# A hybrid trunk layer on eight cores: all-token tiles in pairs, own-token units behind them, and the low parts of the weights on VectorE

**Trace summary.** One profiled execution on the slowest core, in us unless ns is written; L12 is line 12 of the kernel. 1 busy time (PEld: TensorE's weight loads), 2 busy tenths in 40 slices (PEclk: granted clock), 3 DMA queues, 4 the chain that ended last, 5 costly groups with the idle time before them and its releaser, 6 DMA issues.

```text
span 513.6 us, 6883 instructions; the slowest of 8 cores (509.8 to 513.6 us)
## 1 busy us (share of the span) xinstructions
PE 485.8 (95%) x2508; PEld 300.2 (58%) x2508; DVE 273.9 (53%) x497; ACT 217.2 (42%) x371; POOL 80.2 (16%) x53
## 2 busy tenths in 40 slices
PE   4899999999999999999999999999999999999982
PEld 2485556665766586587764665666788853333320
DVE  1756578458864543985448627576551146433212
ACT  3814365225323724763223336774754223422211
POOL 2122112323211130311203212113000000000000
PEclk9999999999999999999999999999999999999996
DMA  8997678877569866345889998999899899999991
GB/s 211 340 338 242 205 220 248 250 215 210 173 198 259 242 196 197 105 150 146 249 241 281 334 298 243 280 344 341 263 307 339 273 259 310 331 343 304 336 328 34
DMA packets 39730, 130.78 MB, mean 255 GB/s; under 512 B 4305, under 2 KB 8657, under 8 KB 39442
## 3 DMA queue, kind: packets, MB, share of 16 engines
q1 hardware_dynamic: 35008, 125.36, 78.6%
q10 hardware_dynamic: 4690, 4.99, 3.6%
HBM read 130.07 MB, written 0.26 MB: 254 GB/s over the span
## 4 chain that ended last, share of the span: by engine, by line
PE 83%; DMA 7%; DVE 4%; ACT 3%; issue 1%; SPq 1%; DVEq 0%; ACTq 0%
PE bank L609 33%; PE bank L694 32%; DMA raw<-in_stream 4%; PE bank L622 4%; DMA h_tok<-in_x 3%; PE bank L702 2%; PE bank L807 2%; PE bank L828 2%; PE bank L862 1%; PE bank L845 1%; PE bank L818 1%; PE bank L821 1%; PE bank L830 1%; PE bank L768 1%; DVE cv L1290 1%
## 5 line engine op out<-in xcount | busy, mean ns | idle before, releaser
L577 POOL TENSOR_TENSOR w_lo<-raw,w_hi 128x1024 fp32r<-128x1024 f32 x31 | 77.2, 2493 | 271.7 <-ACT w_hi L903 271.7
L609 PE MATMUL bank<-h_hi,w_hi 128*128 128x512 f32 (+1 forms) x264 | 105.2, 399 | 1.4 <-issue 1.4
L609 PE MATMUL bank<-h_hi,w_lo 128*128 128x512 f32 (+1 forms) x264 | 101.4, 384 | 0.0
L609 PE MATMUL bank<-h_lo,w_hi 128*128 128x512 f32 (+1 forms) x264 | 101.4, 384 | 0.0
L971 ACT ACTIVATE btmp<-bank 64x512 f32<-64x512 f32 x51 | 29.8, 592 | 120.3 <-PE bank L694 119.7
L694 PE MATMUL bank<-raw,own_st 128*64 128x512 f32 (+1 forms) x288 | 73.8, 601 | 0.0
L1290 DVE SCALAR_TENSOR_TENSOR cv<-xpad,cols,cv 128x512 f32<-128x512 f32 x72 | 68.1, 945 | 2.5
L609 PEld LDWEIGHTS bank<-h_hi,w_hi 128*128 128x128 f32 x264 | 49.6, 188 | 27.9 <-issue 17.9
L609 PEld LDWEIGHTS bank<-h_hi,w_lo 128*128 128x128 f32 x264 | 49.6, 188 | 10.2
L609 PEld LDWEIGHTS bank<-h_lo,w_hi 128*128 128x128 f32 x264 | 49.7, 188 | 9.4 <-issue 0.5
L1288 DVE TENSOR_SCALAR cv<-xpad,cols 128x512 f32<-128x512 f32 x24 | 15.3, 639 | 69.0 <-ACT xpad L935 63.7
(11 more groups left out here) (266 smaller groups left out, 559.6 us busy)
## 6 DMA issues: line engine op xcount, KB each, us to landing
raw<-in_stream SPq DMA_DIRECT2D x234, 512.0 KB, 10.1
h_tok<-in_x SPq DMA_DIRECT2D x4, 512.0 KB, 9.9
xt<-in_x ACTq DMA_DIRECT2D x4, 512.0 KB, 8.6
memT<-in_memT ACTq DMA_DIRECT2D x1, 1024.0 KB, 10.6
mem<-in_mem ACTq DMA_DIRECT2D x1, 1024.0 KB, 9.5
q_tok<-in_x_own ACTq DMA_DIRECT2D x1, 256.0 KB, 10.4
zg<-in_post ACTq DMA_DIRECT2D x1, 256.0 KB, 11.8
zg<-in_fpost ACTq DMA_DIRECT2D x1, 256.0 KB, 9.5
```

The lines of the kernel that those rows point to most:

```text
L577: g.tensor_tensor(w_lo[SLOT[n]][:], raw[SLOT[n]][:], w_hi[ORDER[n] % HI_RING][:].bitcast(F32), ALU.subtract).then_inc(sem("lo_pool"), 1)
L609: last = mm(bank[use % 2][:, c], l[:, w], rr[:, k, c], start=k == 0 and j == 0, stop=k == KT - 1 and j == 2)
```

**Timings so far.**

- time, median of 3 runs: 515.56 us (515.45 to 517.11)
- profiled execution, its own time: 515.47 us
- span of its slowest core (core 4): 513.6 us (others from 509.8)
- TensorE busy: 485.8 us, 95%
- VectorE busy: 273.9 us, 53%
- ScalarE busy: 217.2 us, 42%
- GpSimd busy: 80.2 us, 16%, of it low parts 77.2 us in 31 instructions
- DMA: 130.78 MB, 255 GB/s over the span
- granted TensorE clock: 0.992 of full speed

**Reference program.**

```python
def reference(x, mem, ...):                      # x (1, 512, 1024), float32
    h = rmsnorm(x, norm_mix_pre)
    hq, hf, hi, hog, sz, sxbc, sdt, xq, gate_logits = split(h @ w_in)
    y_hg = hgrn2_mixer(hq, hf, hi, hog, lb, hg_norm_w)        # gated linear recurrence, 8 heads
    y_ssm = mamba2_mixer(sz, sxbc, sdt, conv_w, conv_b, ...)  # causal conv (4 taps), silu, chunked scan, gated group norm
    y_xa = memory_cross_attention(xq, rmsnorm(mem, norm_mem), w_mem_kv)
    gates = sigmoid(gate_logits)
    merged = gates[0] * (y_hg @ w_br_hg) + gates[1] * (y_ssm @ w_br_ssm) + gates[2] * (y_xa @ w_br_xa)
    x = x + rmsnorm(merged @ w_out, norm_mix_post)
    g, u = split(rmsnorm(x, norm_ffn_pre) @ w_ffn_up)
    return x + rmsnorm((silu(g) * u) @ w_ffn_down, norm_ffn_post)
```

**Patch.** The steps from the fourth all-token tile to the second "f" tile are put into another order: two all-token tiles with at most small steps between them, then, behind most pairs, two own-token units. The transposes that need a unit's result ("qkT", "T") mostly follow the first tile of the next pair or a later one. Each "wk" unit stands behind a full unit. ScalarE may make high parts of slabs up to 12 ahead in the stream (6 before), still in a ring of three. VectorE makes all low parts, up to two tiles ahead of the one it is about to convolve, and GpSimd makes none. Two waits are added for the loads of the memory tokens, whose place moved.

```diff
--- before.py
+++ after.py
@@ -70,28 +70,18 @@
 
 STEPS = [("norm",), ("B", "C", 0), ("lb",), ("memTload",),
     ("A", "S", 0), ("A", "S", 1), ("dt",), ("dtT",), ("A", "S", 2), ("dtg",), ("B", "C", 1), ("dtd",),
-    ("A", "S", 3), ("T", "C", 0), ("B", "z", 0), ("dtc",), ("segin",), ("cconv",), ("A", "S", 4), ("dtL",), ("cact",), ("B", "z", 1),
-    ("A", "S", 5), ("sT", 0), ("B", "xq", 0), ("zsilu", 0), ("zsilu", 1),
-    ("A", "S", 6), ("sY", 0), ("B", "xq", 1),
-    ("A", "S", 7), ("sT", 1), ("T", "xq", 0), ("B", "z", 2),
-    ("A", "S", 8), ("sY", 1), ("B", "wk", 0), ("zsilu", 2),
-    ("A", "S", 9), ("qkT", 0), ("B", "wk", 1),
-    ("A", "S", 10), ("sT", 2), ("qkT", 1), ("B", "wk", 2),
-    ("A", "S", 11), ("sY", 2), ("B", "wk", 3), ("qkT", 2), ("memload",),
-    ("A", "S", 12), ("B", "z", 3), ("qkT", 3),
-    ("A", "S", 13), ("sT", 3), ("mst",), ("B", "gate", 4), ("zsilu", 3),
-    ("A", "S", 14), ("sY", 3), ("mss",), ("B", "gate", 5),
-    ("A", "S", 15), ("scores",), ("B", "gate", 2), ("pexp",),
-    ("A", "S", 16), ("sT", 4), ("gsig", 4), ("gsig", 5), ("gsig", 2), ("pnorm",),
-    ("A", "S", 17), ("sY", 4), ("pT",), ("B", "gate", 3), ("ssmq", 0), ("ssmn", 0),
-    ("A", "S", 18), ("pm", 0), ("pm", 1), ("gsig", 3),
-    ("A", "S", 19), ("sT", 5), ("B", "wv", 0),
-    ("A", "S", 20), ("sY", 5), ("B", "wv", 1), ("T", "ssm", 0),
-    ("A", "S", 21), ("xload", 0), ("xload", 1), ("T", "xa", 0), ("sT", 6), ("B", "brxa", 0),
-    ("A", "S", 22), ("xload", 2), ("xload", 3), ("sY", 6), ("merge", "brxa", 0), ("B", "brxa", 1), ("merge", "brxa", 1), ("B", "brssm", 0), ("merge", "brssm", 0),
-    ("A", "S", 23), ("csilu", 23), ("B", "brssm", 1), ("merge", "brssm", 1),
-    ("A", "f", 0), ("sT", 7), ("B", "q", 0),
-    ("A", "f", 1), ("sY", 7), ("hgA", 0), ("hgL", 0), ("B", "q", 1), ("hgB", 0), ("xhi", 0), ("qsilu",), ("hgE", 0), ("own", 0), ("hgC", 0),
+    ("A", "S", 3), ("T", "C", 0), ("B", "z", 0), ("dtc",), ("segin",), ("cconv",),
+    ("A", "S", 4), ("dtL",), ("cact",), ("A", "S", 5), ("sT", 0), ("B", "xq", 0), ("B", "xq", 1), ("zsilu", 0), ("sY", 0),
+    ("A", "S", 6), ("T", "xq", 0), ("A", "S", 7), ("sT", 1), ("B", "z", 1), ("B", "wk", 0), ("sY", 1),
+    ("A", "S", 8), ("qkT", 0), ("A", "S", 9), ("zsilu", 1), ("B", "z", 2), ("B", "wk", 1),
+    ("A", "S", 10), ("qkT", 1), ("A", "S", 11), ("sT", 2), ("B", "gate", 4), ("B", "wk", 2), ("zsilu", 2), ("sY", 2),
+    ("A", "S", 12), ("qkT", 2), ("A", "S", 13), ("sT", 3), ("B", "gate", 5), ("B", "wk", 3), ("memload",), ("sY", 3),
+    ("A", "S", 14), ("qkT", 3), ("mst",), ("A", "S", 15), ("scores",), ("mss",), ("B", "z", 3), ("B", "gate", 2), ("pexp",), ("gsig", 4), ("gsig", 5), ("gsig", 2), ("zsilu", 3),
+    ("A", "S", 16), ("pnorm",), ("A", "S", 17), ("sT", 4), ("pT",), ("B", "gate", 3), ("ssmq", 0), ("ssmn", 0), ("sY", 4), ("pm", 0), ("pm", 1), ("gsig", 3),
+    ("A", "S", 18), ("A", "S", 19), ("sT", 5), ("B", "wv", 0), ("B", "wv", 1), ("sY", 5),
+    ("A", "S", 20), ("T", "ssm", 0), ("xload", 0), ("xload", 1), ("T", "xa", 0), ("A", "S", 21), ("B", "brxa", 0), ("merge", "brxa", 0), ("B", "brxa", 1), ("merge", "brxa", 1),
+    ("A", "S", 22), ("xload", 2), ("xload", 3), ("A", "S", 23), ("sT", 6), ("B", "brssm", 0), ("merge", "brssm", 0), ("csilu", 23), ("B", "brssm", 1), ("merge", "brssm", 1), ("sY", 6),
+    ("A", "f", 0), ("A", "f", 1), ("sT", 7), ("B", "q", 0), ("hgA", 0), ("hgL", 0), ("B", "q", 1), ("sY", 7), ("hgB", 0), ("xhi", 0), ("qsilu",), ("hgE", 0), ("own", 0), ("hgC", 0),
     ("A", "f", 2), ("T", "q", 0), ("ownload",), ("own2", 0), ("B", "gate", 0), ("ssmq", 1),
     ("A", "f", 3), ("hgA", 1), ("hgL", 1), ("ssmn", 1), ("hgB", 1), ("hgE", 1), ("own", 1), ("hgC", 1), ("hgS", 0), ("B", "gate", 1), ("xhi", 1),
     ("gsig", 0), ("gsig", 1),
@@ -193,7 +183,7 @@
             _uses[_b] += 1
 
 HI_RING, RAW_RING = 3, 13
-AHEAD = 6
+AHEAD = 12
 
 
 def slabs_before(step):
@@ -254,8 +244,7 @@
 DIRECT = [n not in SPLIT for n in range(NSLABS)]
 ORDER = [sum(1 for m in SPLIT if m < n) for n in range(NSLABS)]
 HI_BEFORE = {n: SPLIT[i - HI_RING] for i, n in enumerate(SPLIT) if i >= HI_RING}
-LO_POOL = [n != FIRST_SLAB["S", 0] for n in range(NSLABS)]
-LO_COUNT = [sum(1 for m in SPLIT if m <= n and LO_POOL[m] == LO_POOL[n]) for n in range(NSLABS)]
+LO_COUNT = [sum(1 for m in SPLIT if m <= n) for n in range(NSLABS)]
 
 FIRST_BRANCH = [next(s for s in STEPS if s[0] == "merge" and s[2] % 2 == half) for half in range(2)]
 MERGES = [[s for s in STEPS if s[0] == "merge" and s[2] % 2 == half] for half in range(2)]
@@ -570,12 +559,6 @@
                 ch.did(g.memset(seg[:, c:c + 1], 0.0))
             ch.settle()
             pool.sem_inc(sem("consts"), 1)
-            for n in range(NSLABS):
-                if LO_POOL[n] and not DIRECT[n]:
-
-                    pool.wait_ge(sem("hi_ready"), ORDER[n] + 1)
-                    g.tensor_tensor(w_lo[SLOT[n]][:], raw[SLOT[n]][:],
-                                    w_hi[ORDER[n] % HI_RING][:].bitcast(F32), ALU.subtract).then_inc(sem("lo_pool"), 1)
 
 
         @block.tensor
@@ -587,7 +570,7 @@
                 if DIRECT[n]:
                     return pe.wait_ge(sem(f"raw_in{SLOT[n]}"), 16 * (SLOT_USE[n] + 1))
                 pe.wait_ge(sem("hi_ready"), ORDER[n] + 1)
-                pe.wait_ge(sem("lo_pool" if LO_POOL[n] else "lo_dve"), LO_COUNT[n])
+                pe.wait_ge(sem("lo_ready"), LO_COUNT[n])
 
             def take_banks(step):
 
@@ -840,6 +823,7 @@
 
             def scores():
                 pe.wait_ge(sem("qkT"), XH)
+                pe.wait_ge(sem("memT_in"), 16)
                 for pr in range(2):
                     for k in range(KT):
                         last = mm(bank[4][:, pr * NM:(pr + 1) * NM], qkT[:, k, pr * P:(pr + 1) * P], memT[:, k, :],
@@ -1132,6 +1116,7 @@
                 silu(cf[:], cf[:]).then_inc(sem("cf"), 1)
 
             def mem_rstd():
+                wait_small(act, ("qkT", 3))
                 act.wait_ge(sem("mem_in"), 16)
                 for m in range(2):
                     ch.did(f(qk_tok_junk[:], mem[:, m, :], ACT.Square, accum_out=m_ss[:, m:m + 1]))
@@ -1265,16 +1250,14 @@
 
             def lo_parts(upto):
 
-                while made[0] < min(upto + 1, NSLABS):
-                    n = made[0]
-                    if not (LO_POOL[n] or DIRECT[n]):
-                        dve.wait_ge(sem("hi_ready"), ORDER[n] + 1)
-                        TTO(w_lo[SLOT[n]][:], raw[SLOT[n]][:], w_hi[ORDER[n] % HI_RING][:].bitcast(F32),
-                            ALU.subtract).then_inc(sem("lo_dve"), 1)
-                    made[0] += 1
+                for n in SPLIT[made[0]:upto]:
+                    dve.wait_ge(sem("hi_ready"), ORDER[n] + 1)
+                    TTO(w_lo[SLOT[n]][:], raw[SLOT[n]][:], w_hi[ORDER[n] % HI_RING][:].bitcast(F32),
+                        ALU.subtract).then_inc(sem("lo_ready"), 1)
+                made[0] = max(made[0], upto)
 
             def all_tokens(kind, s):
-                lo_parts(FIRST_SLAB[kind, s] + 1)
+                lo_parts(ORDER[FIRST_SLAB[kind, s]] + 3)
                 if kind == "S":
                     dve.wait_ge(sem("a_evac"), A_USE[kind, s] + 1)
                     convolve(s)
@@ -1461,7 +1444,7 @@
                             TTO(h_lo[at], heads(bank[4 + 2 * (t % 2) + half][:], 4), h_hi[at].bitcast(F32),
                                 ALU.subtract).then_inc(sem("h_lo"), 1)
                     if t == TT:
-                        lo_parts(FIRST_SLAB["S", 0])
+                        lo_parts(1)
 
             def lower_bound():
                 dve.wait_ge(sem("cols_in"), 16)
```

**Predicted.** The prediction took TensorE as the bound where the change acts. It summed -2.8 us for joints and +2.4 us for bank stalls to -0.4 us, took 0.3 us off for transposes, and forecast 514.9 us, range 511.5 to 519.5.

**Outcome.** The kernel now needs 6.7% more time.

| | before | changed |
|---|---|---|
| time, median | 516.07 us (515.45 to 517.11) | 550.8 us (550.70 and 550.99, the two undisturbed executions of five) |
| ratio, 95% interval | | 1.0674 [1.0651, 1.0696] |
| slowest core of the profiled execution | 513.6 us | 548.9 us |
| TensorE busy in it | 485.8 us | 497.7 us, the same 2508 matmuls |
| TensorE not busy | 27.8 us | 51.2 us |

The kernel became 6.7% slower, 35 us. (In three of its five executions one die ran at a lower clock, 565.19 to 583.08 us, and on some later chips one die does so in every program, the kernel before too; there the median span of the four cores of the other, undisturbed die is compared, and the text says so.)

What follows compares the result with a forecast made beforehand.

Steps and rivals of the forecast that it cites:

- TensorE is the bound, the low parts on VectorE buy or cost nothing by themselves.: Between 140 and 180 us TensorE is busy all 40 us; VectorE has room for low parts, whose move alone buys nothing.
- The joints, -2.8 us: TensorE's program: adjacent tile pairs save 1.0 us, adjacent units 1.0, fewer small joints and short waits perhaps 0.8.
- the 0.8 us for fewer small joints: TensorE's program: fewer small joints and short waits for fresh results may give 0.8 us more.
- Two-slab units behind full ones, 2.4 us: Four places where a two-slab unit's second half needs the full unit's bank; each stalls about 0.6 us, 2.4 in all.
- 0.3 us of gain: Transposes on TensorE: their longer lead takes 0.3 us off the time.
- The rival, 521 us: VectorE late behind pairs, stalls of 1.5 us and more at a dozen groups, raw ring drained; slower by over 0.3%: 0.35.

**Why the prediction was wrong.**

It forecast no change, 514.9 us in a range up to 519.5, and gave its widest rival 521 us; the kernel took 550.8 us.

**The main cause.** The change lets ScalarE stand in front of slabs that have not landed, and puts small steps of TensorE closer to the results that they need. So TensorE, busy 95% of the span before, stops in its program in several places and partly restarts at half clock. The parts, from median spans of the cores of an undisturbed die (512.1 us before, 543.7 us changed, so 31.6 us; the slowest core of the first chip shows 35.3 us):

- About 14.7 us, the lead of the high parts. ScalarE was allowed high parts up to 12 slabs ahead, in a ring of 14 slabs, and waits for them in the order of its program. It stood 46.6 us for slabs (0.3 us before) and held back the copies behind these waits. With at most 6 slabs ahead, and the low parts just behind the high ones, the same chip gave 532.2 us, 11.5 us less; TensorE's wait for the copy dtT went from 6.5 to 0.8 us and its wait of 2.0 us for yg went away. That kernel waits 3.2 us of its own for a late low part, hence the estimate 11.5 + 3.2. Two other pairs on another chip bear it out: in the old order lead and low parts on VectorE cost some 14 us (538.03 against 524.08 us), and in the new order with low parts on GpSimd the lead alone cost 17.1 us (565.10 against 548.01 us).
- 10.3 us, the dense steps around the attention probabilities. Their transposes stood right behind the scan inputs whose bank they reuse, after a run of ScalarE functions that delayed the copy of S tile 16: one wait of 5.7 us and one of 3.2 us, and clock behind them. With the transposes behind the group's output, the products a tile later and the functions three tiles later, the changed kernel came to 533.4 us. What each of the three moves is worth alone was not measured.
- Some 7 us, the rest of the order. With both of the above gone, on another chip, the kernel still took 521.7 us against 511.7 us before, 10.0 us, and 3.2 of these are the late low part. What is left, 6.8 us, has names in the trace: 3.3 us at two-slab units behind full ones and 3.7 us where two transposes use one bank with no tile between (the clock behind them and the small gains of the new order are not counted). With the old order from S tile 16 on it took 517.2 us; 5.5 us less the 3.2 are 2.3 us for the part of the order ahead of that tile, where the two-slab units are.

**Step by step.**

*"TensorE is the bound, the low parts on VectorE buy or cost nothing by themselves."* The second half held: with low parts on VectorE just behind the high ones 545.84 us, on GpSimd 548.01 us, same order and chip. The intervals of the two overlap, so no gain is shown. The first half was read as if a busy TensorE would stay busy; in the order before, most small steps have a tile of 5.68 us between them and their producer, and TensorE's longest wait behind the first 25 us was 1.7 us.

*The joints, -2.8 us* (small gains where equal work of TensorE is put side by side). The two terms that the trace shows were right or a little small; the 0.8 us for fewer small joints was not measured. Two truly adjacent tiles started at 305.14 and the next step at 316.17, 11.03 us against 2 x 5.68 us (0.33 us saved, 0.24 forecast); two adjacent units took from 317.98 to 324.90, 6.92 us against 2 x 3.59 us (0.26 us saved, 0.11 forecast). Such gains could not show beside 30 us of stalls.

*Two-slab units behind full ones, 2.4 us.* Right in place and mechanism, four waits for a bank; a little larger, 3.3 us together.

*The failed step* is the list of costs, which ended with these 2.4 us and so put two terms at nothing without a reason. The rise of ScalarE's lead from 6 to 12 slabs was in the diff and did not appear in the prediction: about 14.7 us. Nor did the new neighbours of the probability transposes and memory products: 10.3 us. The longer lead of the other transposes was even booked as 0.3 us of gain, and two of them, put in one bank with no tile between, waited 3.7 to 4.4 us. Both can be read without running anything: name the slab that ScalarE waits for and when its buffer came free, and for each small step count what stands between it and its producer.

*The rival, 521 us* (VectorE late behind each pair, stalls of 1.5 us at a dozen groups, a drained ring). It was right in kind at a few places: the 5.7 us at the probability transposes and the 4.4 us at the second transpose end behind VectorE, which has a convolution to do first. But these are few and long, and not a dozen. The ring did not starve TensorE (0.7 us of waits for slabs); it stopped ScalarE.

*The clock* was not in the sum. The granted clock in stretches of 5 us after the third cluster of stalls, changed kernel, slowest core:

```profile
285.00:290.00 5.00, 1.11 (x9) 0.99 (x9) 4.75 (x7) 0.00 (x0) 0.00 (x0) 0.50 0.71 202
290.00:295.00 5.00, 5.00 (x13) 3.94 (x13) 0.15 (x1) 0.60 (x1) 0.00 (x0) 0.50 0.00 0
295.00:300.00 5.00, 5.00 (x23) 2.99 (x24) 1.10 (x2) 1.12 (x2) 0.00 (x0) 0.97 0.12 7
```

```profile
290.53 0.63 PE L592 MATMUL bank<-h_lo,w_hi 128*128 128x512 f32 x1
290.95 0.63 PE L592 MATMUL bank<-h_hi,w_lo 128*128 128x512 f32 x1
```

TensorE was busy 1.11 of the 5 us up to 290; then it worked 5 us without a pause at 0.50 (1.2 of 2.4 GHz), its matmuls 0.43 us apart in place of 0.227, until about 295. Over the kernel the same matmuls took 11.9 us more: on average a stall cost about half as much again as its own length (11.9 on 23.4 us). The Trainium skill, "TensorE: Matmul & The Clock Gate", section "HAM oscillation — how this bites in real kernels", tells of a kernel whose waits between bursts of matmuls put TensorE back to the lower clock, so that the next burst starts slow. The trace agrees, with 0.50 behind the stall.

*What was given back.* At the start of the last stage (down projection) the changed kernel was 40.5 us late (520.4 against 479.9 us), at its end 35.3 us. The stage took 28.5 us, 33.7 before: the stream had run ahead while TensorE stood, and its waits for slabs fell from 4.8 to 0.7 us.

**What to carry to other kernels.**

An engine at 95% busy says that its inputs come in time in this order; before steps are moved, count for each small step what stands between it and the producer of its input and the last reader of its bank. Making work ahead on an in-order engine is only as good as the data is early: with a lead near the depth of the ring the engine waits for a transfer in front of work that others need at once. And price a stall on TensorE at more than its length, since matmuls behind it may run at the lower clock.

**What was not expected of the hardware.**

GpSimd's subtraction holds up VectorE. With the low parts on GpSimd, in the kernel with the new order alone, a line of GpSimd's timeline and the chain that ended last in the same stretch:

```profile
216.96 2.60 POOL L567 TENSOR_TENSOR w_lo<-raw,w_hi 128x1024 fp32r<-128x1024 f32 x1 [7.29 <-ACT w_hi L894]
```

```profile
216.55 0.76 DVE cv L1282
...
217.34 2.78 DVE cv L1282
...
220.14 0.75 DVE cv L1282
```

Of three equal multiply-adds of VectorE, each with two inputs in SBUF, the one that began while GpSimd's instruction ran (216.96 to 219.56) took 2.78 us, the others 0.76 and 0.75; it ended 0.56 us after GpSimd's. From the kernel before to the changed one the mean of the 72 fell from 945 to 752 ns, 13.9 us of VectorE; other groups of its instructions on SBUF tiles became shorter by 18 us in all (the first products of the convolutions from 639 to 545 ns, the running sums from 1479 to 1212 ns). The Trainium skill, "SBUF — State Buffer", section "Terms", says that VectorE and GpSimd take a shared port pair by a lock held for a whole instruction, and that the loser blocks fully; the 2.78 us agree with that. That is why VectorE, given 31 more low parts (37.7 us), was busy only 4.0 us longer, and it fits with the move costing no time.
